# Attention items reordered: gate pairs five items apart, a value item behind each

**Profiler page.** One profiled execution on the slowest core, in us unless ns is written; L12 is line 12 of the kernel. 1 busy time (PEld: TensorE's weight loads), 2 busy tenths in 40 slices (PEclk: granted clock), 3 DMA queues, 4 the chain that ended last, 5 costly groups with the idle time before them and its releaser, 6 DMA issues.

```text
span 1473.4 us, 27630 instructions; the slowest of 8 cores (1458.1 to 1473.4 us)
## 1 busy us (share of the span) xinstructions
PE 1177.0 (80%) x9024; PEld 678.7 (46%) x9024; DVE 783.9 (53%) x1288; ACT 915.5 (62%) x1402; POOL 207.1 (14%) x214
## 2 busy tenths in 40 slices
PE   0468556656449876999999999999999999998788
PEld 0234333333214432465565565565655655655544
DVE  1236334433176642466566576476565665665833
ACT  3365334444234787677877777777778777787610
POOL 3114222222040222000000000000000000001400
PEclk9979888888769998999999999999999999999989
DMA  9915444444350003212220132032022202301413
GB/s 198 221 35 91 83 85 84 85 85 65 81 152 1 1 0 54 30 18 38 44 47 19 35 48 44 8 52 44 16 45 44 41 18 43 48 12 41 175 72 157
DMA packets 68712, 90.62 MB, mean 62 GB/s; under 512 B 38720, under 2 KB 43616, under 8 KB 68576
## 3 DMA queue, kind: packets, MB, share of 16 engines
q0 software_dynamic: 19728, 44.67, 18.7%
q1 hardware_dynamic: 48848, 44.18, 10.8%
HBM read 113.03 MB, written 12.08 MB: 85 GB/s over the span
## 4 chain that ended last, share of the span: by engine, by line
PE 55%; ACT 14%; issue 10%; SPq 7%; DMA 6%; DVE 5%; POOL 1%; ACTq 0%; DVEq 0%; POOLq 0%; another core or an unknown queue 0%
PE bank L565 26%; SPq L313 7%; PE bank L552 5%; PE bank L593 4%; PE bank L642 4%; PE bank L532 4%; PE bank L616 3%; ACT arena L709 3%; DMA arena<-ada_w 3%; PE bank L480 2%; DMA arena<-arena 2%; PE bank L494 2%; PE bank L611 2%; ACT hT L680 2%; PE bank L442 2%
## 5 line engine op out<-in xcount | busy, mean ns | idle before, releaser
L565 PE MATMUL bank<-hT,arena 128*128 128x512 bf16 x2048 | 506.1, 381 | 0.5 <-ACT hT L680 0.5
L565 PEld LDWEIGHTS bank<-hT,arena 128*128 128x128 bf16 x2048 | 200.0, 100 | 183.4 <-issue 2.6
L770 ACT ACTIVATE arena<-bank,epsb 128x512 f32<-128x512 f32 x192 | 132.0, 688 | 108.4 <-PE bank L532 108.4
L801 ACT ACTIVATE arena<-bank 128x512 bf16<-128x512 f32 (+1 forms) x320 | 179.7, 562 | 30.5 <-PE bank L593 30.2
L1042 DVE SCALAR_TENSOR_TENSOR arena<-bank,gq,arena 128x512 bf16<-128x512 f32 x96 | 84.8, 884 | 157.9 <-ACT arena L773 157.9
L593 PE MATMUL bank<-arena 128*128 128x256 bf16 (+1 forms) x768 | 118.4, 250 | 23.1 <-ACT arena L801 23.1
L552 PE MATMUL bank<-arena,hT 128*128 128x128 bf16 x2048 | 135.1, 219 | 0.0
L442 PE MATMUL bank<-hT,arena 128*128 128x512 bf16 x512 | 130.6, 414 | 4.2 <-DMA arena<-w 4.2
L773 ACT ACTIVATE arena<-arena 128x512 f32<-128x512 f32 x192 | 121.1, 631 | 18.0 <-ACT arena L770 0.4
L552 PEld LDWEIGHTS bank<-arena,hT 128*128 128x128 bf16 x2048 | 125.2, 106 | 8.0
L780 ACT ACTIVATE arena<-bank 128x512 bf16<-128x512 f32 x192 | 112.9, 588 | 20.2 <-PE bank L565 18.8
(11 more groups left out here) (99 smaller groups left out, 1597.0 us busy)
## 6 DMA issues: line engine op xcount, KB each, us to landing
arena<-w POOLq DMA_DIRECT2D x80, 256.0 KB, 4.6
arena<-ada_w POOLq DMA_DIRECT2D x24, 512.0 KB, 8.0
xs<-x SPq DMA_DIRECT2D x16, 512.0 KB, 35.2
arena<-arena SPq DMA_DIRECT2D x256, 32.0 KB
arena<-wo SPq DMA_DIRECT2D x16, 512.0 KB, 4.4
y<-xs SPq DMA_DIRECT2D x16, 512.0 KB, 2.6
arena<-w POOLq DMA_DIRECT2D x8, 512.0 KB, 9.4
uT_keep<-arena SPq DMA_DIRECT2D x28, 128.0 KB, 2.2
```

Source lines behind the costliest of these rows:

```text
L565: mm = e.matmul(banks[b][:, :], lhsT=w[:, dc, :], rhs=hT[:, dc, r * 512:(r + 1) * 512], start=(dc == 0), stop=(dc == 7))
L770: e.activation(out=sdt[n % 2][:, :], in_=banks[4][:, :], func=AF.Ln, scale=1.0 / 64, bias=epsb[:, 0:1]).then_inc(sem["ln_q"], 1)
L801: e.activation(out=dst, in_=banks[5][:, 0:tot], func=AF.Exp).then_inc(sem["pexp"], 1)
```

**Old kernel.**

- Time, median of 3 (lowest, highest): 1501.44 us (1476.78, 1548.94)
- The profiled execution: 1475.23 us, span 1473.4 us
- Spans of the cores, granted clock: 1458.1 to 1473.4 us, 0.931 to 0.943
- TensorE matmul busy: 1177.0 us, 80%
- ScalarE busy: 915.5 us, 62%
- VectorE busy: 783.9 us, 53%
- q, k, z projection without a norm sum (918.78 to 920.51 us): 1.73 us
- value projection of groups 1, 2 (915.86 to 918.34 us, less a norm sum of 0.22 and a wait of 0.32): 1.94 us
- Square, Ln, Exp of a q or k on ScalarE: 588, 688, 631 ns
- Exponential of a pack: 562 ns

**Reference program.**

```python
def dilated_attention_mixer(h, w_in, q_norm, k_norm, w_out):
    proj = h @ w_in                       # 3 groups x (q, k, v), then z
...
    for g, (window, dilation) in enumerate(DILATED_GROUPS):
        q = rms_norm(qkv[:, :, g, 0], q_norm[g])
        k = rms_norm(qkv[:, :, g, 1], k_norm[g])
        v = qkv[:, :, g, 2]
        o, lse = dilated_window_group(q, k, v, window, dilation, slopes)
...
    wts = jax.nn.softmax(jnp.stack(lses), axis=0)
    o = jnp.sum(wts[..., None] * jnp.stack(outs), axis=0)
    return (o * jax.nn.silu(z)) @ w_out
```

**Change tried.**

```diff
 ITEMS = [(kind, 0, r) for r in range(4) for kind in "qkv"]
-ITEMS += [(kind, g, 0) for g in (1, 2) for kind in "qkv"]
-ITEMS += [("z", 0, r) for r in range(4)]
-ITEMS += [(kind, g, r) for r in (1, 2, 3) for g in (1, 2) for kind in "qkv"]
+ITEMS += [(kind, 1, 0) for kind in "qkv"]
+
+ITEMS += [("z", 0, 0), ("z", 0, 1), ("v", 2, 0), ("q", 2, 0), ("k", 2, 0)]
+ITEMS += [("z", 0, 2), ("z", 0, 3), ("v", 1, 1), ("q", 1, 1), ("k", 1, 1)]
+ITEMS += [(kind, 2, 1) for kind in "qkv"]
+ITEMS += [(kind, g, r) for r in (2, 3) for g in (1, 2) for kind in "qkv"]
```

**Predicted.** The matmul engine was taken as the bound in attention; gate waits stay 2.6 us, and the net is -0.1 us per head pair (at most 1 either way), times eight. With an uncertain level: 1484 us, range 1466 to 1508.

**Effect.** The kernel needs nearly the same time, 0.2% more.

The changed kernel takes 1479.77 us (median; 22 executions), the kernel before 1476.70 us in as many; the ratio is 1.002 with an interval of 1.0012 to 1.0029. The first three executions of before, with a median of 1501.44 us, had put its level too high: some executions of either kernel, two of those three among them, run longer at a lower granted clock of some cores (0.80 to 0.91 in the changed kernel's, where the others have 0.93 to 0.94), and the ratio leaves them out.

The account below looks back on a forecast made before the run.

Parts of the forecast that it names:

- the gate waits stay: Behind the two gate pairs: ScalarE keeps its blocks of 3.65 us, leaving matmul waits of 1.2 and 1.4 us, 2.6 us again.
- The 5.5 us from scores to scores across a gate pair: Across a gate pair: 3.65 us block, 0.6 us exponential either side and small gaps; matmuls fill only 4.1 to 4.3 us.
- small gaps: On ScalarE across a gate pair: unsized remainder of the 5.5 us, beside the 3.65 us block and two 0.6 us exponentials.
- query, key, query, key costs no more than a saved square wait gives back: In the new run: 2.47 us of ScalarE work a step against 2.17 us of matmuls, about offsetting one saved 0.3 us wait.
- a square wait of 0.3 us saved at group 2: At group 2: spreading the gate pairs saves one wait of the matmul engine for a square, 0.3 us.
- -0.1 us a head pair: Net of all terms in the attention stage per head pair, at most 1 us either way, times eight.
- the forecast's 0.2 us: At the second gate pair: the value item takes the square out (0.6 us off), leaving 1.4 us after 0.68 and 0.96.
- The level: Whole kernel: profiled execution 1475 us, median before 1501 us, so the level was called uncertain; 1484 us predicted.
- The strongest way to a slower end: First gate, two items instead of five after the previous head pair's last gated product, waits 1 us each: about 1492 us.

**Why the prediction was wrong.**

**The main cause.** The change is 0.2% slower because, behind the second gate pair, it lines up query, key, query, key with no value item between. The norm sum of each query or key waits there for its square, which stands on ScalarE behind the Ln and Exp of the item before, and those wait for the norm sum before. Such a step takes 2.67 us for 2.16 us of matmuls; two of them lose 1.0 us a head pair. The value item that now covers the second gate pair gives back 0.7 us: the gate wait and the square wait behind it add up to 1.6 us where they were 2.3 us. The difference, measured at 0.34 us over these six items, is 2.7 us in eight head pairs; the medians differ by 3.1 us. The order is shown by runs as the cause: with that value item alone moved ahead and the gate pairs left side by side, the six items took 15.78 us, as in the changed kernel (15.78), against 15.44 us before; with the changed order and that item alone put back behind its query and key they took 15.43 us, and the kernel took 1475.92 us against 1476.59 us for the kernel before, a ratio of 1.0000 (0.9986 to 1.0015). That the step is set by a loop through both engines is read from the timeline: ScalarE idles 0.29 us in each such step, so neither engine is full.

**That the gate waits stay, right.** The forecast said that two gate pairs keep two blocks of two table loads and two gates on ScalarE, and that each makes the scores two steps on wait whatever the pairs' distance: 1.2 and 1.4 us. The trace of after shows 1.19 and 1.47 us, against 0.97 and 0.68 + 0.96 us before. With the pairs spread and no value item moved ahead, the item that waits at the second pair took 4.12 us as before (4.13), so no backlog of the first pair was there to relieve. With the gates computed by a function of the same table, the waits left both orders and 25 us with them.

That the sizes agree so closely is in part luck. From start to start the two waits are 1.35 and 1.63 us, since the trace's idle times leave out about 0.16 us each; the forecast took 1.94 us for a value item's matmuls, itself read with such an idle time, where an item without a wait shows 1.79 us, and the two errors cancel. The 5.5 us from scores to scores across a gate pair was right (5.53 and 5.58 us), though the terms named for it add up to 4.85 us and leave 0.65 us to "small gaps". The first wait has one group of transposes fewer to cover it, not two.

**That query, key, query, key costs no more than a saved square wait gives back, wrong in size.** This is the step that failed. The forecast put the run at about the 0.3 us by which 2.47 us of ScalarE work exceeds 2.17 us of matmuls, once a head pair, and set against it a square wait of 0.3 us saved at group 2, so that -0.1 us a head pair was left. The run costs two waits of 0.5 us from start to start: the step lasts 2.67 us, longer than the work of either engine, since the work forms a loop through both. At group 2 about 0.2 us was saved: the norm sum of that key stood in an item of 2.70 us for 2.23 us of matmuls, and now stands in the third gate's, 2.67 us for 2.39 us with its transposes. The longer wait at the first gate pair takes that up, and the first half of the stretch is nearly equal, 17.00 against 17.04 us. The value item at the second pair was worth more than the forecast's 0.2 us, 0.7 us, which is why the miss is not larger. In all it was +0.4 us a head pair and not -0.1.

**The level, wrong.** The time of 1484 us was taken between a profiled execution of 1475 us and a median of 1501 us. Set beside that median, it was a forecast of about 1% faster, which the sum of -0.1 us a head pair did not support; more executions put the kernel before at 1476.70 us. The measured 1479.77 us lies inside the range of 1466 to 1508 us, but the direction against the kernel before is the other one.

**The strongest way to a slower end, not what happened.** The first gate, moved closer to the previous head pair's last product, did not wait for it: ScalarE's table load starts 0.02 us after the end of the exponential before it, and in none of the eight head pairs was ScalarE idle before a gate. Line 804 is the exponential, 789 the gate:

```profile
916.44 0.60 ACT L804 ACTIVATE arena<-bank 128x512 bf16<-128x512 f32 x1 [1.09 <-PE bank L596]
917.06 1.28 ACT L789 ACT_TABLE_LOAD   x1
918.35 1.09 ACT L789 ACTIVATE gate_rep<-bank 128x512 bf16<-128x512 f32 x2
919.46 1.28 ACT L804 ACT_TABLE_LOAD   x1
920.75 0.60 ACT L804 ACTIVATE arena<-bank 128x512 bf16<-128x512 f32 x1
```

**What to carry to other kernels.**

Before reordering a software pipeline to spread a costly block, look whether the second block waits longer because of the first or because of its own successors; if the latter, distance buys nothing and only fewer blocks, or shorter ones, help. When items of several kinds alternate, price each pair of neighbours by the time from start to start, not by each engine's work or by idle times alone: a loop of dependencies through two engines can set a step that is longer than the work of either. And an item that fills a gap in one place is missing where it stood.

**What the hardware showed beyond that.**

In the rows above, the block at a gate pair lasts 1.28 + 1.09 + 1.28 us with gaps of 0.02 us between its instructions, 3.69 us from the first load's start to the next exponential. The Trainium skill, ScalarE: Activation LUTs, section "What ACT_TABLE_LOAD costs", gives about 1283 ns for the load, which this trace agrees with (1283 ns mean), and a drain of about 1380 ns besides for every switch, which no row here shows.

Dependent and independent instructions of ScalarE differ in pace: in the changed kernel's timeline the 0.63 us Exp is followed by the square after 0.54 us, while the dependent Exp starts 0.77 us after a Ln of 0.69 us.

With the 41 us of table loads taken off ScalarE the kernel was 25 us faster, though ScalarE was busy for only 62% of the span: work on an engine that is not the bound costs time where the bound engine waits for it, here 1.1 us behind the first gate pair and 2.0 us behind the second in every head pair.
